# Expert loop of a sparse decoder layer: the next block's transposes go between the down products

### Which function is being tuned?

```python
def one_block(args):
    tok_b, gate_b, e = args
    xb = xpad[tok_b]
    hb = jax.nn.silu(xb @ w_gate[e]) * (xb @ w_up[e])
    return (hb @ w_down[e]) * gate_b[:, None]
out = lax.map(one_block, (tok.reshape(n_blocks, EXPERT_BLOCK), gate.reshape(n_blocks, EXPERT_BLOCK), block_e))
return jax.ops.segment_sum(out.reshape(P, D), tok, num_segments=T + 1)[:T]
```

### What was edited?

`gx` and `down` of a turn become one function. It waits for the down weights, the output banks, the hidden rows' low part and the gathered rows; then it issues the twelve down matmuls, and one of the eight transposes ahead of each of the first eight. `gate_up` waits for the low part of each half of its rows where it needs that half, instead of for both at its start. The first two blocks, ahead of the loop, still use `gx`.

```diff
             pe.wait_ge(S["w_lo"], o * UW + UG // 2)
-            pe.wait_ge(S["gx_lo"], 2 * b + 2)
             for h in range(2):
+                pe.wait_ge(S["gx_lo"], 2 * b + 1 + h)
                 if h == 1:
                     pe.wait_ge(S["w_lo"], o * UW + UG)
...
-        def down(b, sl, o):
+        def down_and_gx(b, sl, o, bx, jx, nx):
+
             pe.wait_ge(S["w_lo"], o * UW + UW)
             wait(pe, S["o_act"], b)
             wait(pe, S["o_dve"], b)
             pe.wait_ge(S["ht_lo"], b + 1)
-            for n in range(2):
-                last = split_mm(mx[n][:], [((hth[:, k, :], htl[:, k, :]), unit(sl, UG + 2 * k + n)) for k in range(KE)])
+            units = {(n, k): unit(sl, UG + 2 * k + n) for n in range(2) for k in range(KE)}
+            terms = [(n, x, w, k == 0 and f == 0, k == KE - 1 and f == 2) for n in range(2) for k in range(KE)
+                     for f, (x, w) in enumerate(((hth, 0), (hth, 1), (htl, 0))) for x, w in [(x[:, k, :], units[n, k][w])]]
+            pe.wait_ge(S["gath"][jx], nx)
+            for t, (n, x, w, first, final) in enumerate(terms):
+                if t < KD:
+                    h, kk = t // 4, t % 4
+                    if kk == 0:
+                        wait(pe, S["gx_lo"], 2 * bx + h - 1)
+                    flip = M.transpose(tp[h][:, kk * P:(kk + 1) * P], xg[jx][:, t * P:(t + 1) * P], ident[:])
+                    if kk == 3:
+                        flip.then_inc(S["gx_filled"], 1)
+                last = M.matmul(mx[n][:], x, w, start=first, stop=final)
             last.then_inc(S["o_filled"], 1)
...
-                gx(b + 1, i, 16 * q + 16 * (1 + half))
-                down(b - 1, sl_d, o_d)
+                down_and_gx(b - 1, sl_d, o_d, b + 1, i, 16 * q + 16 * (1 + half))
                 ht(b)
                 gate_up(b + 1, 1 - j, sl_g, o_g)
```

### What did one profiled run look like?

The page is one execution under the profiler, slowest core; times in us unless marked ns, Lnnn a source line. Parts: engine busy times, 40 slices in busy tenths (PEclk is TensorE's granted clock), DMA queues, the critical chain, the costliest instruction groups (busy, mean ns, idle before and its releaser), DMA issues.

```text
span 2997.4 us, 55690 instructions
## 1 busy us (share of the span) xinstructions
PE 2627.9 (88%) x11778; PEld 2009.8 (67%) x11779; DVE 1673.3 (56%) x3490; ACT 1061.9 (35%) x2214; POOL 907.9 (30%) x1173
## 2 busy tenths in 40 slices
PE   6898898889888749999999998999999999999960
PEld 1165665666567328877788887878787788888850
DVE  1026876786678443265554566666645654445537
ACT  1021212222211123254443455555544544444422
POOL 0022213423440433323333333333333333323326
PEclk9999898999996769999999999999999999999985
DMA  7861011011101226578887798898988787777785
GB/s 255 327 258 43 36 37 57 29 44 48 43 9 70 90 64 167 110 215 237 239 237 192 203 279 268 251 285 258 279 241 231 203 231 218 191 189 217 196 254 197
DMA packets 258266, 524.47 MB, mean 175 GB/s; under 512 B 22622, under 2 KB 156727, under 8 KB 258196
## 3 DMA queue, kind: packets, MB, share of 16 engines
q1 hardware_dynamic: 201444, 326.77, 31.8%
q0 software_dynamic: 56768, 197.06, 27.2%
HBM read 392.56 MB, written 131.92 MB: 175 GB/s over the span
## 4 chain that ended last, share of the span: by engine, by line
PE 62%; issue 10%; DVE 10%; POOL 6%; ACT 4%; DMA 4%; ACTq 2%; DVEq 1%; SPq 0%; POOLq 0%
PE zb L1492 29%; PE mx L1492 14%; DVE mx L935 5%; PE mx L1348 5%; PE tp L1505 4%; PE zb L1326 4%; POOL list_d L537 3%; PE zb L1290 3%; ACT b_wh L819 2%; DMA b_big<-in_w_ada 2%; PE zb L1441 1%; DVE b_wl L1186 1%; PE ly L1538 1%; DMA b_win<-in_w_down 1%; POOL b_pa L510 1%
## 5 line engine op out<-in xcount | busy, mean ns | idle before, releaser
L1492 PE MATMUL zb<-b_wh,b_xh 128*128 (+1 forms) x1456 | 589.8, 405 | 32.0 <-DVE b_wl L1186 27.8
L623 POOL DMA_INDIRECT acc_d<-b_ob,b_sidx x180 | 301.9, 1677 | 1001.4 <-DVE b_ob L1210 404.0
L1492 PE MATMUL zb<-b_wh,b_xl 128*128 (+1 forms) x1456 | 573.9, 394 | 0.0
L1492 PE MATMUL zb<-b_wl,b_xh 128*128 (+1 forms) x1456 | 573.0, 394 | 0.0
L1186 DVE TENSOR_TENSOR b_wl<-b_win,b_wh (+1 forms) x780 | 481.1, 685 | 153.6 <-ACT b_wh L819 153.6
L819 ACT CAST b_wh<-b_win (+1 forms) x780 | 420.7, 623 | 148.0 <-issue 125.0
L935 DVE SCALAR_TENSOR_TENSOR mx<-b_a_buf,b_wdw,mx 128x256 f32<-128x256 f32 x928 | 364.2, 483 | 0.0
L1326 PE MATMUL zb<-b_hT,b_win 128*128 128x256 f32 x1536 | 343.2, 386 | 1.1 <-DVE b_mrow L895 0.8
L1492 PEld LDWEIGHTS zb<-b_wh,b_xh 128*128 128x128 f32 x1456 | 276.7, 190 | 86.8 <-issue 34.7
L1326 PEld LDWEIGHTS zb<-b_hT,b_win 128*128 128x128 f32 x1536 | 296.8, 194 | 46.6 <-ACT b_mixP L682 1.8
L1492 PE MATMUL mx<-b_wh,b_hth 128*128 x720 | 296.6, 412 | 28.1 <-DVE b_htl L1174 26.0
(11 more groups left out here) (241 smaller groups left out, 3026.9 us busy)
## 6 DMA issues: line engine op xcount, KB each, us to landing
b_win<-in_w_gate SPq DMA_DIRECT2D x64, 1024.0 KB
b_win<-in_w_up SPq DMA_DIRECT2D x64, 1024.0 KB
b_win<-in_w_down SPq DMA_DIRECT2D x64, 1024.0 KB
b_big<-in_w_ada SPq DMA_DIRECT2D x12, 2048.0 KB, 9.3
acc_d<-b_x1b SPq DMA_DIRECT2D x1, 9216.0 KB, 36.1
b_xin<-in_x_prompt SPq DMA_DIRECT2D x16, 512.0 KB, 3.3
b_big<-in_w_ada_final SPq DMA_DIRECT2D x4, 2048.0 KB, 7.9
b_xres<-in_x_prompt SPq DMA_DIRECT2D x16, 512.0 KB
```

Source lines behind the costliest of these rows:

```text
L623: G.indirect_dma_start(acc_d, bass.IndirectOffsetOnAxis(ap=sidx[i][:, 0:1], axis=0), ob[i][:], None, compute_op=ALU.add).then_inc(S["scatb ...
L1492: last = M.matmul(o, lhs, rhs, start=(first and n == 0), stop=(final and n == len(terms) - 1))
```

### What were the times without the change?

| what | value |
|---|---|
| median of 3 runs | 3003.8 us (3000.74 to 3004.22) |
| profiled execution: own time, span | 2999.2 us, 2997.4 us |
| busy share of the span: PE, PEld, DVE, ACT, POOL | 88%, 67%, 56%, 35%, 30% |
| chain that ended last: PE, issue, DVE, POOL, ACT, DMA | 62%, 10%, 10%, 6%, 4%, 4% |
| of it PE `zb` L1492 (gate/up), PE `mx` L1492 (down), PE `tp` L1505 | 29%, 14%, 4% |
| loads of an expert's gate, up and down weights | 64 each, 1024 KB |
| transposes of gathered rows (L1505) | 1456, 189.7 us busy, 273 ns mean |

### What did the forecast say?

The prediction took TensorE as nearly always busy in the expert loop, with the chain behind its stalls moving. Added stalls of 55 us (down), 13 us (gate/up) and 30 us (new) made 98 us, so 3100 us, between 3035 and 3150.

### What happened to the run time?

Slower: a run takes 6.6% more time than it did.

The changed kernel takes 3201.6 us (median of 4 runs, 3197.9 to 3208.3) against 3004.0 us before (median of 4): a ratio of 1.066, 95% interval 1.064 to 1.068. It is 198 us slower, twice the loss that was forecast.

A forecast was written before the change was run, and what follows sets the result against it.

The forecast's parts named there:

- the copies would come about 1.4 us later: ScalarE, expert beginnings: the last transpose comes 1.6 us later, partly hidden, so the rounding after the copies starts about 1.4 us later.
- 0.87 us of transposes would no longer hide under the wait: TensorE, before the down products: transposes now stand behind the wait for the hidden rows' low half, adding 0.87 us per stall.
- 25 stalls before the down products that exist and grow by 2.2 us: TensorE's 25 waits for the hidden rows' low half, 26.0 us before, each lose 1.4 + 0.87, about 2.2 us: 55 us.
- some 30 new ones of about 1 us: Some 30 expert beginnings without a stall before should now stall by about 1 us each: 30 us, an estimate.
- The turn that the forecast had read: Timeline before: transposes begin at 1811.76, copies 1812.40, rounding 1816.11; next turn's down product starts at 1823.18 after 1.06 us idle.
- The turns that "just fit": Some 30 expert beginnings among the 64 experts loaded, without a stall before, expected to stall by about 1 us each.
- At the gate/up products 13 us more: TensorE's nine waits for rounded gate/up weights, 27.8 us before, each grow by 1.4 us: 13 us.
- longer stalls may lower the clock: TensorE after longer stalls: a remark that its clock may also fall, with no time added to the sum.
- transposes one by one cost TensorE what they cost in a run: TensorE, each block: eight transposes take 0.87 us in a run and should cost the same one by one.
- The strongest way to the other side: Weights' landing holds the rounding, no stall lengthens, output buffers free sooner: near 2990 us; faster by over 0.2% given 0.07.

### Why was the prediction wrong: right chain, half the cost?

**The main cause.** The change lost 198 us (3004.0 to 3201.6 us) because it takes TensorE's transposes from where the other engines' chain needs them, early. In a turn that begins an expert, ScalarE copies the transposed rows before it rounds the next weights, and VectorE brings the hidden rows' low half behind that. With products between them and a wait ahead of them the transposes come late; TensorE's idle time in the loop rose from 61 to 178 us, and TensorE's clock, granted at 1.2 in place of 2.4 GHz after many of the stalls, took another 59 us, an estimate. Late signals alone, with TensorE's order as before, cost 111 us; the transposes behind the wait alone, in a run, cost 72 us (slow register loads on ScalarE, more frequent in these two runs, probably make both figures somewhat larger than the share itself); the split wait of gate/up alone cost nothing (ratio 0.9995, 0.9985 to 1.0005).

**The direction and the mechanism were right.** The forecast said that the copies would come about 1.4 us later and that 0.87 us of transposes would no longer hide under the wait. The copies came 1.66 us later (1.54 to 3.20 us after SiLU began), and the hidden rows' low half 1.34 us later.

**The number of stalls was right, their sum nearly, by luck.** Forecast were 25 stalls before the down products that exist and grow by 2.2 us (to 1.06 + 2.2 = 3.3 us), and some 30 new ones of about 1 us: 85 us of idle time more. There were 54, and 111 us more (26.0 to 136.7 us). But all are alike, 2.5 us in the mean, and the sum came near because two errors cancelled in part. The turns that stalled before grew only from 1.1 to 2.5 us (23 turns, 32 us where 2.2 us each would be 51). In 22 of these 23 a register load on ScalarE or VectorE had taken over 0.6 us where some 0.3 us is the median, and after the change fewer turns have such a load (15 of 63, 25 before). The turn that the forecast had read is one of them: its rounding began 2.64 us after the copies, with a load of 1.50 us in between, where the median is 1.55 us. The turns that "just fit" had no slack and took nearly the whole loss, 2.5 us each (31 turns, 75 us where 30 us was forecast). At the gate/up products 13 us more were forecast, and 13 us came (27.8 to 41.0 us).

**The step that failed: the clock had no price.** The prediction ended its sum with the remark that longer stalls may lower the clock, and gave it 0 us. It cost about 59 us, more than half of the 102 us by which the forecast was low. Most of the rest is idle time (118 us in the loop where 98 us was forecast) and the smaller step below. The trace of before already had the price in its timeline, at one of the nine waits of gate/up:

```profile
1804.70 0.79 PE L1492 MATMUL zb<-b_wh,b_xh 128*128 x1 [3.03 <-DVE b_wl L1186]
...
1805.72 0.63 PE L1492 MATMUL zb<-b_wh,b_xl 128*128 x1
1806.14 0.63 PE L1492 MATMUL zb<-b_wh,b_xh 128*128 x1
```

and its windows show the clock there:

```profile
1805.00:1807.40 2.40, 2.40 (x6) 1.87 (x6) 2.40 (x6) 2.40 (x7) 0.00 (x0) 0.50 1.01 345
1808.00:1811.50 3.50, 3.50 (x17) 2.87 (x16) 2.18 (x4) 0.00 (x0) 3.19 (x2) 1.00 0.95 368
```

After 3.03 us of idling the products start 0.42 us apart, at a granted clock of 0.50, and 0.23 us apart once it is 1.00 again. The forecast itself made stalls of about 3.3 us (1.06 + 2.2), as long as this one, so this row belonged in the sum. In the loop of before, 13 us were lost at half clock, all of it after these nine waits, so 1.5 us each; for the 25 long stalls of the forecast that is some 37 us, an estimate. After the change every stretch of half clock follows a stall, and 30 of the 54 stalls before the down part have one behind them. That it is the idling which lowers the clock was shown by filling it: in the changed kernel with a branch ahead of the down products (3489 us), twenty transposes of a constant in place of one, in the turns that stall, took 71 us off and cut the time at half clock from 290 to 140 us.

**A smaller step that failed.** The forecast said that transposes one by one cost TensorE what they cost in a run. In an undisturbed turn the eight transposes and twelve down products take 3.70 us one by one and 3.61 us in a run, about 16 us over 180 turns, an estimate. The kernels with the split wait and the transposes in a run, behind the wait or with late signals, have undisturbed turns of 9.34 and 9.32 us, as before (9.32), and the changed kernel has 9.40. So mixing has a price, but it is not the main cause; what it costs in turns with a stall was not measured by itself. Some 9 us of the 202 us by which the loop grew remain unexplained.

**The strongest way to the other side did not come.** It was that the rounding is held by the landing of the weights. From the end of the copies to the rounding the mean time stayed 1.7 us while the copies moved by 1.66 us: the rounding follows the copies. Where the profile of before names the landing as what ended ScalarE's wait (15 times, 1.5 us in the mean), the wait is no longer than that step is elsewhere (1.55 us in the median).

### What carries over to other kernels?

A transfer or transpose that feeds other engines is priced by when they hear of it, not by what it costs its own engine: before moving it, follow the queue of each consumer to what that queue delivers next. When work moves behind a wait, every wait that just fits is counted as a stall of the full loss, and a stall is priced with the clock that follows it, read from the nearest long stall in the trace. A quick test for such a change is to leave the order as it is and delay only the signal.

### What did the runs show of the hardware?

After stalls of 2 to 3 us TensorE's clock often stood at half (after 30 of the 54 before the down part): it was 1.00 in the stall before 1983.36 us and 0.50 from 1984.30 us on, while TensorE was already busy again. That the low clock is the state of rest, and that activity lifts it, is what the Trainium skill states (TensorE: Matmul & The Clock Gate, What's actually happening); the trace agrees, with the clock back at 1.00 in the window from 1990 us on, after a stretch of work at 0.50.

A branch on TensorE with two register loads, in each turn, was not small: with hardly any work under it, it took the kernel from 3201.6 to 3489.1 us, 1.6 us for each of 180 turns, the stalls and the half clock that followed from it included (290 us at half clock in place of 160).

A register load from the block table took ScalarE 0.28 us in the median, but over 0.6 us in 30 of 537 cases before the change, up to 1.60 us, and in 126 and 138 of 537 in the two kernels with the transposes in a run behind the wait and with late signals. Why was not tested.
